# Second key section ahead of the first query section, own inputs after its split, throwaway products at the start, exponentials behind a copy

### What does this kernel compute?

```python
def rmsnorm(x, g):
    y = xf * lax.rsqrt(jnp.mean(xf * xf, axis=-1, keepdims=True) + RMS_EPS)
    return (y * g.astype(jnp.float32)).astype(x.dtype)

def project(h, w_in, pos):
    z = h @ w_in
    ...
    qa = rope_partial(za[:, :, 0], pos)
    ka = rope_partial(za[:, :, 1], pos)
    va = za[:, :, 2].reshape(n, s, A_HEADS, A_V)
    ...
```

### What was edited?

The second key section is loaded and projected ahead of the first query section. The own inputs `xg` are made in a step of their own, after the second key section's split, instead of slab by slab. TensorE does 18 products of constants before the first slab. The exponentials of the A heads are moved behind the next copy of a key or value product, or to the combination that reads them, whichever comes first.

```diff
@@ -152,7 +152,7 @@
 TURNS = ("turn_k", "turn_a", "values", "d_turn", "turn_ob", "b_turn", "d_pick", "d_back", "turn_o")
 GATES = U_GATE
 QUERY, KEY, VALUE = range(3)
-FIRST_CHUNKS = [(KEY, 0), (QUERY, 0), (KEY, 1), (QUERY, 1), (KEY, 2), (QUERY, 2), (VALUE, 0), (QUERY, 3), (VALUE, 1),
+FIRST_CHUNKS = [(KEY, 0), (KEY, 1), (QUERY, 0), (QUERY, 1), (KEY, 2), (QUERY, 2), (VALUE, 0), (QUERY, 3), (VALUE, 1),
                 (QUERY, 4), (VALUE, 2), (QUERY, 5), (QUERY, 6)]
 CHUNK_ORDER = FIRST_CHUNKS + [(kind, s) for s in range(NG, SECTIONS) for kind in (KEY, VALUE)]
 SPLIT_ORDER = [c for c in CHUNK_ORDER if c[0] != QUERY]
@@ -178,7 +178,7 @@
 LAST_PRODUCTS = [last_of(c) for c in SPLIT_ORDER[1:]]
 SPLITS_AT = LAST_PRODUCTS[:-1]
 RAW0, RAW1, IN_KEYS0, IN_KEYS1, IN_PROB, IN_PAGES0, IN_PAGES1 = range(7)
-HOME_OF = [RAW0, RAW1, IN_KEYS0, IN_KEYS1, RAW0, RAW1, IN_PROB, IN_PAGES0, IN_PAGES1, RAW0, IN_KEYS1, RAW1, RAW0, IN_PROB]
+HOME_OF = [RAW0, IN_KEYS0, RAW1, IN_KEYS1, RAW0, RAW1, IN_PROB, IN_PAGES0, IN_PAGES1, RAW0, IN_KEYS1, RAW1, RAW0, IN_PROB]
 HOME_OF += [1 - l % 2 for l in range(len(CHUNK_ORDER) - len(HOME_OF))]
 K3, LAST_Q = CHUNK_ORDER.index((KEY, NG)), CHUNK_ORDER.index((QUERY, SECTIONS - 1))
 assert K3 == LAST_Q + 1
@@ -274,6 +274,21 @@
                 if late and out[-1][0] == "d_turn":
                     out.append(late.pop(0))
         return out + late
+
+    def copied_first(steps):
+
+        out, held = [], None
+        for step in steps:
+            if step[0] == "combine" and held:
+                out, held = out + [held], None
+            if step[0] == "exp" and step[1] >= BH:
+                held = step
+            else:
+                out.append(step)
+            if step[0] in ("k", "v") and held:
+                out, held = out + [held], None
+        assert held is None
+        return out
 
     def scaled_in_time(steps):
 
@@ -306,8 +321,8 @@
         tiles = [("v", s, i) for i in range(len(tiles_of(s)))]
         return tiles[:at] + [("turn_k", s, 0)] + tiles[at:]
 
-    steps = [("first", 0, 0), ("q", 0, 0), ("first_out", 0, 0)] + squares(3, 5) + [("q", 0, 1)] + squares(5, 6)
-    steps += [("k", 1, 0)] + squares(6, 7) + [("k", 1, 1)] + squares(7, 8) + q(1)
+    steps = [("first", 0, 0), ("k", 1, 0), ("own", 0, 0), ("first_out", 0, 0)] + squares(3, 4) + [("k", 1, 1)] + squares(4, 6)
+    steps += q(0) + squares(6, 8) + q(1)
     steps += [("k", 2, 0), ("mean", 0, 0), ("k", 2, 1), ("q", 2, 0), ("table", 0, 0), ("q", 2, 1)]
     steps += rotations(0) + rope_q(0) + rotations(1) + first_values(0, 4)
     steps += q(3) + rope_q(1) + rotations(2) + [("v", 1, 0), ("index", 0, 0), ("v", 1, 1), ("turn_k", 1, 0)]
@@ -322,13 +337,14 @@
                                              past(*spread[pair:pair + 2])))
         else:
             steps += finish(*units)
-    return scaled_in_time(steps)
+    return scaled_in_time(copied_first(steps))
 
 
 
 SHIFT_ROWS = 256
 SHIFTS = [(g, at, min(SHIFT_ROWS, w - DEC_T - at)) for g, w in enumerate(WIN) for at in range(0, w - DEC_T, SHIFT_ROWS)]
 SHIFT_AFTER = 10
+OPENING = 18
 
 
 def blocks_of(unit):
@@ -803,6 +819,9 @@
                         mm.then_inc(s_wfree, 1)
                 mm.then_inc(s_first, 1)
 
+            pe.wait_ge(s_set, 2)
+            for _ in range(OPENING):
+                nc.tensor.matmul(t_ps[1][:, 0, :], keep["ones"][:, :], keep["ones"][:, :], start=True, stop=True)
             for step in order:
                 kind, n, i = step
                 if step in products:
@@ -1262,8 +1281,6 @@
                     ins = nc.vector.scalar_tensor_tensor(h_lo[:, k, dst], x_in[k][:, src], gain[:, k:k + 1],
                                                          h_hi[:, k, dst].bitcast(F32), ALU.mult, ALU.subtract)
                 ins.then_inc(s_lo, 1)
-                nc.vector.tensor_scalar(xg[:, k, P:OWN], x_in[k][:, SEQ:TOK], gain[:, k:k + 1], None, ALU.mult)
-                nc.vector.tensor_scalar(xg[:, k, 0:P], x_in[k][:, 0:P], gain[:, k:k + 1], None, ALU.mult).then_inc(s_xg, 1)
 
             def set_lambda():
 
@@ -1301,6 +1318,11 @@
                     split(1)
                     for k in (1, 2):
                         add_square(k)
+                elif kind == "own":
+                    for k in range(KT):
+                        nc.vector.tensor_scalar(xg[:, k, P:OWN], x_in[k][:, SEQ:TOK], gain[:, k:k + 1], None, ALU.mult)
+                        nc.vector.tensor_scalar(xg[:, k, 0:P], x_in[k][:, 0:P], gain[:, k:k + 1], None,
+                                                ALU.mult).then_inc(s_xg, 1)
                 elif kind == "square":
                     add_square(n)
                     if n == KT - 1:
```

### What did one profiled run look like?

The page is one execution under the profiler, slowest core; times in us unless marked ns, Lnnn a source line. Parts: engine busy times, 40 slices in busy tenths (PEclk is TensorE's granted clock), DMA queues, the critical chain, the costliest instruction groups (busy, mean ns, idle before and its releaser), DMA issues. The chain is left out here.

```text
span 624.4 us, 11686 instructions; the slowest of 8 cores (619.3 to 624.4 us)
## 1 busy us (share of the span) xinstructions
PE 588.1 (94%) x4762; PEld 530.3 (85%) x4762; DVE 273.0 (44%) x680; ACT 198.0 (32%) x439; POOL 82.1 (13%) x106
## 2 busy tenths in 40 slices
PE   2999999999999999999999999899989799999995
PEld 3999999887878878878898888687789699999994
DVE  3783886413563346543474157524332522222002
ACT  4774253323423324423423334224232210001110
POOL 2030220121221333332122121000000000000000
PEclk9999999999999999999999999989999799999998
DMA  7996516632466658695444342299766488888980
GB/s 203 315 303 234 158 37 186 219 136 68 136 181 207 202 141 247 208 267 168 169 148 130 113 135 68 76 297 300 234 203 237 139 279 283 287 281 285 298 274 36
DMA packets 34437, 123.14 MB, mean 197 GB/s; under 512 B 5536, under 2 KB 9152, under 8 KB 31392
## 3 DMA queue, kind: packets, MB, share of 16 engines
q1 hardware_dynamic: 24624, 83.24, 41.2%
q0 software_dynamic: 9760, 39.16, 20.9%
HBM read 119.88 MB, written 7.96 MB: 205 GB/s over the span
## 5 line engine op out<-in xcount | busy, mean ns | idle before, releaser
L889 PE MATMUL p_z<-p_whi,h_hi 128*128 128x256 f32 x336 | 98.1, 292 | 0.6 <-ACT p_val L1140 0.5
L889 PE MATMUL p_z<-p_whi,h_lo 128*128 128x256 f32 x336 | 94.2, 280 | 0.0
L889 PE MATMUL p_z<-p_wlo,h_hi 128*128 128x256 f32 x336 | 94.2, 280 | 0.0
L1673 PE MATMUL m_b<-m_h,ring 128*128 128x136 f32 x704 | 84.9, 285 | 3.9 <-DVE m_h L1788 3.9
L1673 PEld LDWEIGHTS m_b<-m_h,ring 128*128 128x128 f32 x704 | 84.4, 195 | 4.3 <-issue 4.0
L869 PE MATMUL p_z<-h_hi,p_whi 128*128 128x344 f32 (+1 forms) x224 | 72.8, 325 | 2.9 <-ACT p_kT L1120 2.4
L889 PEld LDWEIGHTS p_z<-p_whi,h_hi 128*128 128x128 f32 x336 | 63.2, 188 | 8.9 <-ACT p_val L1140 4.8
L869 PE MATMUL p_z<-h_lo,p_whi 128*128 128x344 f32 (+1 forms) x224 | 70.3, 314 | 0.0
L869 PE MATMUL p_z<-h_hi,p_wlo 128*128 128x344 f32 (+1 forms) x224 | 70.3, 314 | 0.0
L889 PEld LDWEIGHTS p_z<-p_wlo,h_hi 128*128 128x128 f32 x336 | 63.3, 188 | 0.0
L889 PEld LDWEIGHTS p_z<-p_whi,h_lo 128*128 128x128 f32 x336 | 63.3, 188 | 0.0
(11 more groups left out here) (269 smaller groups left out, 859.0 us busy)
## 6 DMA issues: line engine op xcount, KB each, us to landing
ring<-w_own SPq DMA_DIRECT2D x94, 512.0 KB, 5.1
p_raw<-w_sections SPq DMA_DIRECT2D x13, 1024.0 KB
old_win_sample<-state_win POOLq DMA_DIRECT2D x8, 512.0 KB, 8.4
p_kT<-w_sections SPq DMA_DIRECT2D x3, 1024.0 KB, 14.7
p_pages<-xT SPq DMA_DIRECT2D x4, 516.0 KB, 15.5
p_prob<-w_sections SPq DMA_DIRECT2D x2, 1024.0 KB, 7.0
p_pages<-w_sections SPq DMA_DIRECT2D x2, 1024.0 KB, 9.8
b_kT<-win_kT SPq DMA_DIRECT2D x1, 1664.0 KB, 16.6
```

What stands on the lines that cost most here:

```text
L889: mm = nc.tensor.matmul(z[:, 0:CW], a[:, k, tok], b[:, k, :], start=(k == 0 and part_ == 0), stop=(k == KT - 1 and part_ == 2))
L1673: mm = nc.tensor.matmul(out, w[:, k * P:(k + 1) * P], h2[:, k, :], start=(k == 0), stop=(k == KT - 1))
```

### What were the times without the change?

| | before |
|---|---|
| median of 3 runs | 627.02 us (625.92 to 628.87) |
| profiled execution, its own time | 626.26 us |
| span of the slowest core in it (core 0) | 624.4 us |
| spans of the 8 cores | 619.3 to 624.4 us |
| TensorE busy | 588.1 us (94%) |
| VectorE, ScalarE busy | 273.0 us (44%), 198.0 us (32%) |
| data moved per second, 28 to 32 and 36 to 40 us | 288 and 317 GB/s |
| transfers' share of the 16 DMA engines, 8 to 56 us | 0.95 to 1.09 in every stretch |
| weight section of 1,024 KB into `p_prob`, issue to landing | 7.0 us |
| the first small load, 16 KB, issue to landing | 1.8 us |
| first products, four of the first slab and four of the second | 1.50 us and 0.86 us |
| ScalarE starts on the third slab (waited for its transfer) | 16.33 us |
| TensorE's wait on a query copy at 37.9 us | 0.49 us |
| second query section starts on TensorE | 40.8 us |

### What was expected?

The prediction took TensorE to set the pace where the change acts, with the cost in late loads. It summed 627.0 + 7.7 (later second query section) + 1.0 (slower clock) - 1.5 (removed waits) = 634.2 us, range 629.0 to 638.5.

### Faster or slower?

The kernel now needs 2.2% more time.

| | before | after |
|---|---|---|
| median time, us | 627.24 (4 runs, 625.92 to 628.87) | 641.71 (4 runs, 640.51 to 658.99) |
| ratio to before, with 95% interval | | 1.0223 (1.0197 to 1.0249) |
| time of the profiled execution, us | 626.26 | 641.68 |
| spans of the 8 cores, us | 619.3 to 624.4 | 631.5 to 639.9 |
| TensorE busy on the slowest core, us | 588.1 | 600.4 |

The kernel is 14.5 us slower. The time of a core varies by some microseconds from one execution to the next, so the mean over the eight cores of one profiled execution shows better where the time went.

A forecast was written before the change was run, and what follows sets the result against it.

The forecast's parts named there:

- the chain through the loads: Opening: both loads start 9 to 15 us later, the key section lands near 44, and the copy TensorE needs comes at 46.6.
- the second query section 7.7 us later: Opening: after some 7 us of TensorE idling for the key copy, this section starts near 48.5 us, not 40.8: +7.7 us.
- a slower clock after so long a pause: TensorE after its idle time in the opening: a slower clock may add 1 us.
- the exponentials behind the copies and the 0.5 us give back about 1.5: Removing waits behind key copies (2.4 us in all) and one query copy (0.5 us) gives back about 1.5 us.
- the throwaway products bring nothing: Start: the first slab may run at full clock, but the third arrives only at 16.33 us, so most gain becomes waiting.

### Why the direction was right and the size was half of it

**The main cause.** The kernel got slower by 14.5 us, and most of that because the own inputs (the inputs of the core's own tokens times the gain) are now made after the second key section's split. Those of the first two slabs are the last to read a buffer that the second query section's load waits for, and the loads stand in line, so two loads of 1 MB started at 34.4 and 34.8 us on core 0 instead of 20.6 and 26.0. ScalarE waited for the second of them, the third key section, with a finished key product to copy behind its split, and TensorE paused for that copy, 7.6 us in the mean of the cores. In the opening, from the start to the second half of the third query section, TensorE lost 10.2 us (68.6 against 58.5, mean of the cores). With the own inputs of the first two slabs alone made early again, the loads started at 19.4 and 24.4 us on core 0, the opening was 8.3 us shorter and the kernel took 632.9 us. With that done in a kernel whose exponentials were in their old place, the opening was 7.6 us shorter and the time fell from 636.9 to 629.3 and 629.8 us. The second cause is the move of the exponentials behind the next copy: 4.1 us, measured with that move alone in the kernel before (630.8 to 633.1 us, ratio 1.0075, 1.0044 to 1.0105).

**Right: the chain through the loads.** The prediction said that the loads wait for own inputs, start near 35 us, land near 44, are split before the ready key product is copied, and that TensorE goes on at 46.6 us. The trace of core 0 has 34.4, 43.95 and 46.47. Part of this closeness is luck: the loads were issued 1.0 us sooner than the 35.4 us that were worked out, and from there to the split it took 9.5 us, not 8.6; over the eight cores the split began at 40.9 to 45.1 us. The term itself, the second query section 7.7 us later, was well sized: it began at 49.8 us instead of 40.1 in the mean of the cores, and 1.6 of these 9.7 us belong to the slow clock. What stopped TensorE was the late load together with ScalarE's order: with the one copy put ahead of the split TensorE did one more product without a pause, and then the pause came at the next copy and was 7.0 us. The Trainium skill, "TensorE: Matmul & The Clock Gate", in the table at its head, gives ScalarE's queue as a strict FIFO; the trace agrees: ScalarE stood 8.53 us before the split with a finished product to copy behind it.

**Mis-sized: the clock.** The prediction put "a slower clock after so long a pause" at 1 us. It was about 2: on core 0, 16 query products took 4.00 us after the pause, at a granted clock of 0.50 (the 1.2 GHz level), where the same 16 ahead of it took 2.09. From the end of the pause to the end of the second query section the eight cores took 8.0 us in the mean. With 22 throwaway products in the pause, the four cores that then idled 0.8 to 1.6 us kept the full clock and took 6.05 us for it, the four that idled 4.1 us or more took 8.1 to 8.4. The Trainium skill, "TensorE: Matmul & The Clock Gate", Part 1, says that "the default state is throttled, and activity releases the throttle"; both halves of that trace agree with it.

**Wrong: the exponentials.** The step that failed is "the exponentials behind the copies and the 0.5 us give back about 1.5". I counted the 2.4 us of waits that a copy behind an exponential causes, and did not follow the exponential itself. These waits did vanish, but the probabilities were then combined later, and the transposes that read them waited 6.6 us in seven waits on the slowest core, where before there had been one wait of 0.8 us. With that move alone in the kernel before, 4.1 us were lost where about 1 was to be gained. With the exponentials put back in the changed kernel, the old 2.4 us were there again, the new waits gone, and the time 636.9 us.

**Right: the throwaway products bring nothing.** TensorE was done with the first keys, and began its next product, at 29.5 us in the mean of the cores, where it was 29.7 before. In both kernels ScalarE waited for the third slab's transfer (until 16.33 us on core 0 before, 15.15 after). With only the exponentials moved and no throwaway products it was 29.5 us too, so they cost nothing that can be seen either.

**The sum.** Predicted: 7.7 + 1.0 - 1.5 = +7.2 us. Measured on the means of the cores: +10.2 in the opening (1.0 us of wait for own inputs, 7.6 us of pause, 2.5 us of products that took longer, 1.9 of them in the slow stretch behind the pause, less 0.7 us of a removed wait on a query copy and 0.2 us of earlier start), +4.5 in the middle, and -0.3 at the end. Of the part that was missed, the exponentials are 5 us, the clock about 1, and about 1 is spread over the opening.

**Open.** With the own inputs of the first two slabs early and the exponentials in their old place, the kernel is at 1.0042 (1.0018 to 1.0066) of the one before. The rest of 2.1 us lies in the opening, in three parts: TensorE's waits are 0.9 us longer (the key copy still comes late by 0.8 to 2.5 us on six of the eight cores), the first keys end 0.5 us later, and the products behind them take 0.7 us longer (in that stretch four cores have a granted clock below 1, where two had before). The last two parts may be scatter between executions. That the new order of the sections causes this rest is not shown: no run took the order by itself away.

### What carries over to other kernels?

When an operation is moved, ask what its semaphore (the counter that others wait on) frees besides its reader: here the cheap own inputs of 0.4 us a slab guarded a buffer, and through one queue in order they held up 2 MB of weights. When an operation is put off so that another comes first, follow the one that is put off to its own reader, and count the new wait against the old. And measure a pause on TensorE with what comes after it: here 7.6 us idle brought another 1.9 us at the slower clock.

### What did the runs show of the hardware?

- Throwaway products at the start did not carry the full clock safely through. In the changed kernel core 0 idled 2.24 us behind them and did the first four products of the first slab in 1.66 us, at a granted clock of 0.50 until about 13 us. With the own inputs of the first two slabs early and the exponentials in their old place, it idled 3.08 us, did the first four in 0.97 us at a clock of 1.00, and later fours of the same slabs in 1.50 us at 0.50, before it came back to 0.87 us.
- After the same idle time the granted clock was not the same. At the start of the products with the attention's output (`m_b<-obT`, 460 to 480 us) TensorE waits 2.4 us on every core in both kernels; the 32 products behind that wait took 3.94 us on one core of eight before (core 1, granted clock 1.00) and on two of eight after, and 5.3 to 5.6 us on the others (core 2 before: 5.61 us at 0.69). This moves single cores by up to 1.7 us from one execution to the next, and is one reason to compare means of the cores.
